# Nine norm products moved to GpSimd, 48 modulation columns computed as VectorE dots, projections ordered after their destination, last output cut finer

## The diff under test

Five things. (1) In the nine norms ahead of the mixer and of FFN2 (`sub > 0`), the four products of x with the reciprocal root go from VectorE to GpSimd; the scaling and shifting after them stays on VectorE and ScalarE. (2) The 24 modulation chunks (48 columns) in FFN1 are no longer matmuls: rows of the transposed matrix are loaded in f32 by the SyncE queue and each column is one VectorE multiply with accumulation against silu(c), which is loaded broadcast over the partitions. (3) The matmuls of K, Q and V get, as a dependence, all users of the place in SBUF that their result goes to. (4) The output matmuls of the FFNs depend on the gate row. (5) The last block's output is stored in pieces of 4, 2, 1 and 1 feature tiles instead of 4 and 4. The priority ramps and some costs that the scheduler reckons with are other numbers.

```diff
@@ ramps
-RAMPS = {"v0a": (6.86, 12.16), "k0a": (10.15, 11.87), "k0b": (10.76, 11.77), "v0b": (12.6, 12.7),
...
+RAMPS = {"v0a": (15.79, 26.94), "k0a": (11.47, 11.96), "k0b": (8.74, 14.91), "v0b": (12.63, 17.13),
...
+    def users(self, ap):
+        d = {}
+        for c in self.cells(ap):
+            for x in self.rd.get(c, ()):
+                d[x.idx] = x
+            if c in self.wr:
+                d[self.wr[c].idx] = self.wr[c]
+        return list(d.values())
...
-    ada_d = din("w_ada", [36, 128, 2048])
+    ada_d = din("w_ada", [12, 128, 2048])
+    adat_d = din("w_adat", [48, 128, 1024])
+    crow_d = din("crow", [128, 1024])
...
+    ADS = [view(o_expb + 4096 * i, F32, (1024,)) for i in range(2)]
+    CCB = view(o_kq, BF16, (1024,))
+
+    def ada_dot(j, deps=()):
+        wt = ADS[j % 2]
+        S.op("sp", lambda e: e.dma_start(out=wt, in_=adat_d[j - 24]), writes=[wt], dma="d_ads%d" % (j % 2), nbytes=1 << 19,
+             deps=deps)
+        S.op("dve", lambda e: e.scalar_tensor_tensor(out=wt, in0=wt, scalar=1.0, in1=CCB, op0=ALU.mult, op1=ALU.mult,
+                                                     accum_out=MOD[:, j:j + 1]),
+             reads=[wt, CCB], writes=[wt, MOD[:, j:j + 1]], cost=1.22)
@@ norm_apply
-            tt(tb, xp, rb, ALU.mult, [xp, rs], [tb], 1.1)
+            if sub > 0:
+                tt(tb, xp, rb, ALU.mult, [xp, rs], [tb], 2.3, eng="pool")
+            else:
+                tt(tb, xp, rb, ALU.mult, [xp, rs], [tb], 1.22)
@@ ffn, unit
-            if ada_next[0] < 36 and n > 20 and n % 3 == 0:
-                c = ada_next[0]
-                ada_load(c, [uops[max(0, n - 7)]])
-                t = Tile()
-                ada_mm(c, t, c)
-                ada_out(t, c, 1)
+            if ada_next[0] < 72 and n > 22 and n % 4 != 0:
+                j = ada_next[0]
+                if j == 24:
+                    S.op("sp", lambda e: e.dma_start(out=ADS[1], in_=crow_d), writes=[ADS[1]], dma="d_ads1", nbytes=1 << 19,
+                         deps=[uops[10]])
+                    act(CCB, ADS[1], AF.Silu, reads=[ADS[1]], writes=[CCB], cost=1.0, tset=SILU)
+                ada_dot(j, [uops[max(0, n - 4)]])
                 ada_next[0] += 1
-                if ada_next[0] == 36:
+                if ada_next[0] == 72:
+                    lo, hi = 24, 72
+                    tt(MOD[:, lo:hi], MOD[:, lo:hi], CST[:, 8 + lo:8 + hi], ALU.add, [MOD[:, lo:hi], CST], [MOD[:, lo:hi]], 0.17)
                     for r in range(3, 9):
                         der(r)
@@ ffn, outp
-                S.op("pe", mm, reads=[w for w in wos] + [ACTB[:, jl, b, :] for jl in range(nk)], writes=[t],
+                S.op("pe", mm, reads=[w for w in wos] + [ACTB[:, jl, b, :] for jl in range(nk)] + [DER[:, 3 * sub + 2, :]], writes=[t],
                      cost=mmc(nk, 512))
@@ ffn, stores
-                            for n in range(0, 8, 4):
...
+                            for n, w in ((0, 4), (4, 2), (6, 1), (7, 1)) if b == blocks[-1] else ((0, 4), (4, 4)):
...
@@ v_tile (kq_unit gets deps=S.users(dst) in the same way)
-        S.op("pe", mm, reads=[WV[0], WV[1], H[:, b, :, :]], writes=[tl], cost=mmc(16, 256), stream="v")
         dst = V[:, ti, :, 0:64]
+        S.op("pe", mm, reads=[WV[0], WV[1], H[:, b, :, :]], writes=[tl], cost=mmc(16, 256), stream="v", deps=S.users(dst))
...
```

More of the change, by code:

```diff
@@ L633, in norm_apply @@
                         out=hk(b, kt), in0=ti, scalar1=s1, scalar2=s2, op0=ALU.mult, op1=ALU.add),
-                        reads=[ti, sc, sh], writes=[hk(b, kt)], cost=0.49)
+                        reads=[ti, sc, sh], writes=[hk(b, kt)], cost=0.6)
     def norm_early(b):
@@ L691, in ffn @@
     def ffn(wi_d, wo_dd, sub, blocks, first):
-        ada_next = [12] if first else [36]
+        ada_next = [24] if first else [72]
         ucount = [0]
@@ L805, in ffn @@
                         if not first:
-                            for n in range(0, 8, 4):
-                                S.op("sp", lambda e, n=n, b=b: e.dma_start(out=outT[b - 1][:, n:n + 4, :],
-                                                                           in_=XB[:, b - 1, n:n + 4, :]),
-                                     reads=[XB[:, b - 1, n:n + 4, :]], dma="d_st", nbytes=1 << 20,
+                            for n, w in ((0, 4), (4, 2), (6, 1), (7, 1)) if b == blocks[-1] else ((0, 4), (4, 4)):
+                                S.op("sp", lambda e, n=n, w=w, b=b: e.dma_start(out=outT[b - 1][:, n:n + w, :],
+                                                                                in_=XB[:, b - 1, n:n + w, :]),
+                                     reads=[XB[:, b - 1, n:n + w, :]], dma="d_st", nbytes=w << 18,
                                      deps=[RELOAD[b]] if b in RELOAD else ())
@@ L889, in mm @@
             return ins
-        S.op("pe", mm, reads=[wt, H[:, b, :, :]], writes=[raw], cost=mmc(8, 512), also=[ss], stream="kq")
+        if which == "k":
+            dst, g = KT[:, b % 3, ft, :], CST[:, 105:106]
+        else:
+            q = b - 1
+            dst, g = QTS[q // 2][:, ft, (q % 2) * TB:(q % 2 + 1) * TB], CST[:, 104:105]
+        S.op("pe", mm, reads=[wt, H[:, b, :, :]], writes=[raw], cost=mmc(8, 512), also=[ss], stream="kq", deps=S.users(dst))
         i = sqk_pos[0] % 2
@@ L899, in kq_unit @@
         act(rs, rs, AF.Exp, scale=-0.5, reads=[rs], writes=[rs], cost=0.63, tset=EXP)
[L900 to L904, removed]
         stt(dst, lambda: pst(raw), g, rs, ALU.mult, ALU.mult, [raw, rs, CST], [dst], 0.75)
@@ L1240, in _prep @@
     shared = {
-        "w_ada": np.stack([_cols(w_ada, 256 * cc, 256) for cc in range(36)]),
+        "w_ada": np.stack([_cols(w_ada, 256 * cc, 256) for cc in range(12)]),
+        "w_adat": w_ada.T[3072:].reshape(48, 128, 1024),
         "w1i": ffn_in(f("w_ffn1_in")[0]),
@@ L1281, in _prep @@
         m["cst"] = cst
+        m["crow"] = np.ascontiguousarray(np.broadcast_to(c[b], (128, D)))
         in_maps.append(m)
```

## The computation

```python
def modulate(h, shift, scale): return h * (1 + scale) + shift
def swiglu(h, w_in, w_out):
    a, b = jnp.split(h @ w_in, 2, axis=-1)
    return (jax.nn.silu(a) * b) @ w_out
...
cc = jax.nn.silu(c)
mod = (cc @ w_ada[l] + b_ada[l]).reshape(b, N_ADA, D_MODEL)
sh1, sc1, gt1, sh2, sc2, gt2, sh3, sc3, gt3 = [mod[:, i, None, :] for i in range(N_ADA)]
h = modulate(rms_norm(x, g_ffn1[l]), sh1, sc1)
x = x + 0.5 * gt1 * swiglu(h, w_ffn1_in[l], w_ffn1_out[l])
h = modulate(rms_norm(x, g_mix[l]), sh2, sc2)
x = x + gt2 * token_mix(h, w_in[l], q_gain[l], k_gain[l], rel_bias[l], w_attn_out[l],
                        w_pool_group[l], pool_scale[l], w_pool_out[l], w_o[l])
h = modulate(rms_norm(x, g_ffn2[l]), sh3, sc3)
x = x + 0.5 * gt3 * swiglu(h, w_ffn2_in[l], w_ffn2_out[l])
```

## The kernel as it stood

| | |
|---|---|
| time, median of 3 | 1545.3 us (1543.4 to 1545.4) |
| profiled execution | 1544.76 us, span of the slowest core 1543.2 us |
| spans of the 8 cores | 1537.7 to 1543.2 us, granted clock 0.989 to 1.0 of full speed |
| PE (TensorE) | busy 1486.7 us, 96% of the span |
| DVE (VectorE) | busy 815.5 us, 53% |
| ACT (ScalarE) | busy 451.3 us, 29% |
| POOL (GpSimd) | busy 119.4 us, 8% |
| chain that ended last | PE 91%, DMA 3%, DVE 3%, issue 2%, ACT 1% |
| stores of the output | 8 of 1 MB, 3.9 us from issue to landing (median) |

### Profiler output for the unedited kernel

One profiled execution on the slowest core, in us unless ns is written; L12 is line 12 of the kernel. 1 busy time (PEld: TensorE's weight loads), 2 busy tenths in 40 slices (PEclk: granted clock), 3 DMA queues, 4 the chain that ended last, 5 costly groups with the idle time before them and its releaser, 6 DMA issues.

```text
span 1543.2 us, 23259 instructions; the slowest of 8 cores (1537.7 to 1543.2 us)
## 1 busy us (share of the span) xinstructions
PE 1486.7 (96%) x8336; PEld 703.2 (46%) x8336; DVE 815.5 (53%) x1290; ACT 451.3 (29%) x630; POOL 119.4 (8%) x170
## 2 busy tenths in 40 slices
PE   2899999999999999999999999999999999999998
PEld 1344444444444444454564454444444444444443
DVE  2366344172272756678765568746453616162644
ACT  3470111101101036468855453523401010101010
POOL 1100100100001012200000000203000000000000
PEclk9999999999999999999999999999999999999999
DMA  9951433513515211430044363347132221211022
GB/s 204 243 102 28 76 69 55 99 25 69 96 28 102 48 41 38 123 60 15 1 93 86 56 130 63 69 82 116 28 55 53 44 42 16 47 28 28 1 110 109
DMA packets 24303, 107.13 MB, mean 69 GB/s; under 512 B 2816, under 2 KB 3072, under 8 KB 21760
## 3 DMA queue, kind: packets, MB, share of 16 engines
q0 software_dynamic: 21312, 75.67, 29.0%
q1 hardware_dynamic: 2880, 29.98, 5.6%
HBM read 168.71 MB, written 12.58 MB: 117 GB/s over the span
## 4 chain that ended last, share of the span: by engine, by line
PE 91%; DMA 3%; DVE 3%; issue 2%; ACT 1%; POOL 0%; DVEq 0%; ACTq 0%; POOLq 0%
PE ps L714 44%; PE ps L742 21%; PE ps L1081 7%; PE ps L887 4%; PE ps L1113 4%; PE ps L1094 3%; DMA arena<-w_ada 3%; PE ps L1027 2%; DVE arena L513 1%; PE ps L933 1%; PE ps L969 1%; PE ps L870 1%; DVE arena L519 1%; PE ps L563 1%; PE ps L609 1%
## 5 line engine op out<-in xcount | busy, mean ns | idle before, releaser
L714 PE MATMUL ps<-arena 128*128 128x512 bf16 x3152 | 694.4, 381 | 4.4 <-DVE arena L519 4.0
L507 ACT ACTIVATE arena<-ps 128x512 bf16<-128x512 f32 (+3 forms) x426 | 268.5, 652 | 946.3 <-PE ps L714 790.4
L714 PEld LDWEIGHTS ps<-arena 128*128 128x128 bf16 x3152 | 307.8, 98 | 376.3 <-issue 16.2
L519 DVE SCALAR_TENSOR_TENSOR arena<-ps,arena 128x512 f32<-128x512 f32 (+1 forms) x500 | 360.4, 748 | 73.6 <-ACT arena L507 22.6
L513 DVE TENSOR_TENSOR arena<-arena,ps 128x512 bf16<-128x512 bf16 x198 | 135.1, 687 | 486.8 <-PE ps L714 476.1
L742 PE MATMUL ps<-arena 128*128 128x512 bf16 x1584 | 345.0, 379 | 1.3 <-DVE arena L513 1.2
L742 PEld LDWEIGHTS ps<-arena 128*128 128x128 bf16 x1584 | 154.4, 98 | 188.3 <-issue 5.5
L513 DVE TENSOR_TENSOR arena<-arena 128x1024 f32<-128x1024 f32 (+8 forms) x228 | 173.6, 780 | 33.8 <-ACT arena L507 27.6
L1081 PE MATMUL ps<-arena 128*128 128x512 bf16 x512 | 116.3, 379 | 1.4 <-ACT arena L507 1.0
L507 ACT ACTIVATE arena<-arena 128x512 f32<-128x512 f32 (+2 forms) x86 | 89.3, 1053 | 35.2 <-DVE arena L519 20.8
L1081 PEld LDWEIGHTS ps<-arena 128*128 128x128 bf16 x512 | 49.1, 98 | 59.8 <-issue 2.4
(11 more groups left out here) (65 smaller groups left out, 516.6 us busy)
## 6 DMA issues: line engine op xcount, KB each, us to landing
arena<-w_ada POOLq DMA_DIRECT2D x36, 512.0 KB, 8.8
arena<-w_gate POOLq DMA_DIRECT2D x24, 512.0 KB, 8.5
arena<-w1i POOLq DMA_DIRECT2D x22, 512.0 KB, 6.5
arena<-w3i POOLq DMA_DIRECT2D x22, 512.0 KB, 5.3
arena<-x SPq DMA_DIRECT2D x5, 2048.0 KB, 15.5
outT<-arena SPq DMA_DIRECT2D x8, 1024.0 KB, 3.9
arena<-w1o POOLq DMA_DIRECT2D x10, 512.0 KB, 6.8
arena<-w_kqvu POOLq DMA_DIRECT2D x10, 512.0 KB, 7.6
```

The source lines that it names most:

```text
L507: return e.activation(out=o, in_=i, func=func, scale=scale)
L519: return e.scalar_tensor_tensor(out=out, in0=in0() if callable(in0) else in0, scalar=scalar, in1=in1() if callable(in1) else in1, op0=op0, ...
L714: ins = e.matmul(pst(t), lhsT=w[:, kt, :], rhs=hk(b, kt), start=(kt == 0), stop=(kt == 7))
```

## Expected

The prediction took TensorE to bound the kernel, so work leaving it saves time. It summed 1545.3 - 9.8 (modulation chunks) - 1.5 (last store) - 1 (mixer) = 1533 us, range 1524 to 1542.

## On the chip

About level: a run takes 0.48% more time than it did.

| | before | after |
|---|---|---|
| time, median of 5 | 1544.9 us | 1551.9 us (1550.6 to 1552.5) |
| ratio | | 1.0048, 95% interval 1.0034 to 1.0062 |
| span of the slowest core | 1543.2 us | 1550.4 us (cores 1541.3 to 1550.4) |
| FFN1 to the first block of its last group, by core | 503.9 to 507.2 us | 495.6 to 503.9 us |
| the other four blocks of that group | 88.3 to 90.0 us | 91.9 to 93.6 us |

The change made the kernel slower by 7 us. Every kernel's time is the median of a kernel's fast runs, those in which no die ran at a lower granted clock. Ratios are to the kernel before as it was timed beside each kernel (1543.3 to 1544.9 us).

A forecast was written before the change was run, and what follows sets the result against it.

The forecast's parts named there:

- Moving 36 products of 1.22 us relieves VectorE of 44 us: Mixer norms: VectorE, busy 62 of 80 us, is relieved by moving 36 products, 44 us in all, to GpSimd.
- A norm becomes about 4 us longer, mostly ahead of its use: Norms: if GpSimd takes 2.2 us per product, each norm lengthens about 4 us, mostly before its result is needed.
- I expect no stall from this in FFN1: FFN1: 48 dots add about 59 us to VectorE, lifting its load to about three quarters, without a stall.
- The 9.8 us of matmuls: FFN1: taking 24 modulation chunks off TensorE, each worth 0.41 us, saves 9.8 us.
- The store at the end: End of kernel: storing a quarter of the 1 MB last should save some 1.5 us of the final 4.2 us.
- 1 us gained: Mixer: relieving VectorE, matmuls waiting for their destination and the new order together gain 1 us.
- The other side: Mixer and FFN2: slow GpSimd products, or VectorE slowed beside them, stall TensorE 15 to 20 us; about 1551 us; slower 0.09.

## Review

### Why the prediction was wrong

It forecast 1533 us; the kernel took 1551.9. The main cause of the outcome is the move of the norms' products to GpSimd. With the modulation dots placed later the kernel took 1548.6 us; with every engine's order kept and only those 36 products cut to a sixteenth of their columns, it fell to 1528.3 us. FFN1's last four blocks, beside which norms are made, went from 91.9 to 85.0 us (88.3 to 90.0 in the kernel before), the mixer from 437-443 to 427-433 us (429 to 430 before). That prices the GpSimd products in the order in which they stand; it is no comparison with the same order and the products on VectorE, which was not run.

- **"Moving 36 products of 1.22 us relieves VectorE of 44 us" failed.** This is the step that decided. VectorE's shift-and-scale instructions (product times scale plus shift), which stayed, went from 596 to 1262 ns, 40 us more in all (60 x 0.67), because they stand still until the GpSimd product beside them ends. VectorE gained next to nothing, and its queue now stops for 2 us at a time with the drains of PSUM behind it. TensorE, out of banks, waits: 5.9 us in the last group of FFN1, 6.2 us at the V matmuls, 4.3 us at the last output projection. The Trainium skill states the contention, in "GPSIMD Engine Reference", section 8, Key points: GpSimd shares its SBUF interfaces with VectorE and contends with VectorE instructions "in a 2-port perf mode or with two SBUF inputs". The trace agrees for instructions with two SBUF inputs (0.69 us became 2.46); the shift-and-scale has one, and no row shows the mode that it runs in, only that it too waits for the whole GpSimd instruction (0.53 us became 2.4).
- **The sign could have been read from the trace of before.** GpSimd already ran 18 additions there. One of them overlaps a shift-and-scale that took 1.97 us instead of 0.55:

```profile
652.22 2.12 POOL L513 TENSOR_TENSOR arena<-arena 128x1024 bf16<-128x1024 bf16 x1 [0.27 <-ACT arena L507]
652.66 1.97 DVE L632 TENSOR_SCALAR arena<-arena 128x512 bf16<-128x512 f32 x1
```

  The prediction priced GpSimd's own instruction (2.2 us reckoned, 2.36 measured) and did not look at what ran beside it on VectorE.
- **"A norm becomes about 4 us longer, mostly ahead of its use"** took the norm's length for the only cost, and it was charged nothing. How the loss divides between the standstill and the longer norm is settled for the end of FFN1 only: with the shift-and-scale moved to ScalarE and the products just as long, the 5.9 us of waits there vanished and the four blocks took 85.0 us, as with the products cut short. So the longer norm cost nothing there. In the mixer that run made TensorE wait for ScalarE (1558.4 us in all), so the division there stays open.
- **"I expect no stall from this in FFN1" failed on some cores.** The 9.8 us of matmuls did leave: with each dot (a modulation column computed on VectorE) put behind its own unit's product, FFN1 up to its last group's first block took 494 to 497 us on all cores against 504 to 507 before, about 10 us less. As changed, though, the scheduler set each dot where it thought the load would land. On the slowest core loads took 3.3 to 8.9 us, 32 of 48 dots waited and VectorE idled 70 us ahead of them. FFN1 took anything from 496 to 504 us, by core. The time counts the slowest core, which kept 3.3 us of the gain. Putting the dots later gave back 3 us of the total.
- **The store at the end** was mis-sized: VectorE's last instruction to the end of the span fell from 4.2 to 3.4 us, 0.8 us, not 1.5. A quarter of the bytes lands in 3.2 us against 3.9 for the whole megabyte.
- **"1 us gained" in the mixer, by less load on VectorE, the wait for the destination and the new order,** came out with the wrong sign: on the slowest core the mixer took 9.6 us more and FFN1's last four blocks 1.9 us more. One of the two idle stretches that the step rests on, from 560 to 640 us, is FFN1's last group and not mixer. The new priorities and the wait are not to blame by themselves: with GpSimd products and without them the kernel was slower still (mixer 443 to 447 us, about 1560 us) than with them (437 to 440). With the products on VectorE the new priorities were worst (1579.3 us), so what the place of the products costs hangs on the order around them.
- **The other side** was named in the prediction: GpSimd slowing VectorE beside it and stalling TensorE by 15 to 20 us, 1551 us, at a chance of 9 in 100. That VectorE would be slowed was right, and the weight was too small. That the number fits is partly luck: TensorE lost 11.5 us at the end of FFN1 and in the mixer, and most of the rest is the 6.5 us of the dots' gain that did not come.

Without the GpSimd part, the new priorities and the wait, dots (placed later) and pieces make the kernel faster, but by less than forecast: 1540.6 us, ratio 0.9983. FFN1 gains its 10 us there, and the newly built order loses 10 us in the mixer with no product on GpSimd. So the GpSimd products explain the mixer's loss in the order that the change has, while the order that the scheduler builds without them loses as much in another way: there the products of two norms stand back to back on VectorE, ahead of the drains of V. Which of the scheduler's changed costs or dependences leads to that was not tried, and neither was one fixed order with the products on either engine.

### What to carry to other kernels

Before moving work to GpSimd, look in the trace for any VectorE instruction that already overlaps a GpSimd one and compare it with its unhindered form: work that leaves VectorE can come back as standstill of what stays. In a queue executed in order, an instruction that waits for a load is better placed by the worst landing than by the reckoned one, because the slowest of eight cores sets the time. When an experiment goes through a scheduler, keep the order of the engines fixed (same costs, less work) or the run tests the order and not the suspect; and remember that less work prices the work, not its place.

### What the runs showed of the hardware

VectorE instructions were held by a GpSimd product or addition on SBUF, until it ended, in two forms: one input and output in SBUF (the shift-and-scale, 0.53 to 2.4 us), and two inputs in SBUF. The timeline of the kernel after shows the second form, a product that takes 0.69 us otherwise, beside a GpSimd product that ends at 1058.41:

```profile
1056.06 2.35 POOL L524 TENSOR_TENSOR arena<-arena 128x1024 f32<-128x1024 f32 x1 [0.55 <-DVE arena L657]
1056.49 2.46 DVE L524 TENSOR_TENSOR arena<-arena 128x512 bf16<-128x512 f32 x1
```

Another, at 975.95, was held through two additions back to back and took 3.20 us.

VectorE instructions with an input in PSUM were not held. In the kernel after, over all cores, 181 drains of 128x512 (a multiply and add with one input in PSUM) start inside a GpSimd product or addition, and their median is 0.74 us against 0.75 us elsewhere. Nor were ScalarE's (0.81 us at 567.32, inside a GpSimd product).
